# Reordering the opening of a pool-and-retention encoder block, its decay tables, its weight queue and its query and gate groups

## The diff under test

Several edits are joined: w_out is no longer cast ahead into DRAM (its last three slabs are loaded as float32 and cast in the load); hT is laid out tile by tile; the first copy of each odd block goes to VectorE; the opening issues the first tile's groups and each norm a step earlier; the decay tables become a generator, stepped twice per pool group, with two temporaries; the shift products get a ring of four slots, and seven of their sixteen steps stand between the passes; the query and gate groups of a head are interleaved. The second norm writes tile 2 of h2 in place instead of through DRAM.

```diff
-    NWS = 3
+    NWS = 0
...
-    hT = ar.at(o_hT, (KC, S), BF16)
+    hT = [ar.at(o_hT + t * 16384, (KC, 512), BF16) for t in range(4)]
...
-            if half == 0:
+            if half == 0 and m % 2 == 0:
                 sc.op("act", lambda e, o=o, i_=i_: e.activation(out=o, in_=i_, func=AF.Copy), writes=[PB[bank], B_hTa[m]])
             else:
-                sc.op("dve", lambda e, o=o, i_=i_: e.tensor_copy(out=o, in_=i_), writes=[PB[bank], B_hTb[m]])
+                sc.op("dve", lambda e, o=o, i_=i_: e.tensor_copy(out=o, in_=i_), writes=[PB[bank], B_hTb[m] if half else B_hTa[m]])
...
-        wr = [B_T, B_rt[0]]
+        def tmp():
+            i = ttc[0] % 2
+            ttc[0] += 1
+            return ttmps[i], B_rt[i]
+
         for h in range(NH):
...
-            sc.op("act", lambda e, h=h: e.activation(out=DmT[:, h, :], in_=ttmp, func=AF.Exp), reads=[B_rt[0]], writes=[B_T, B_tabm])
+            sc.op("act", lambda e, h=h, tt_=tt_: e.activation(out=DmT[:, h, :], in_=tt_, func=AF.Exp), reads=[Bt], writes=[B_tabm])
+            yield
...
-    ring_in = Ring([W0, W1, A0, W0,
-                    W1, A0, W0, A0,
-                    W1, W0, A0, W0,
+    ring_in = Ring([W0, W1, A0, W1,
+                    A0, W0, W1, A0,
+                    W0, W1, A0, W0,
                     W1, A0, W0, W1,
                     A0, W0, W1, A0])
     ring_ada = Ring([sW[2], sA[1]])
+    kva, kvb = slot("kva", o_KV0), slot("kvb", o_KV0 + 8192)
+    ring_sh = Ring([sW[2], sA[1], kva, kvb, sW[2], sA[1], kva, sW[2]])
...
-            if 8 <= win_n[0] < 8 + NWS:
-                precast_out(win_n[0] - 8)
...
-    def alternate(ga, gb):
-        live = [ga, gb]
+    def alternate(ga, gb, lead=0, on_first=None):
+        for _ in range(lead):
+            next(ga)
+            yield
+        live = [gb, ga] if lead else [ga, gb]
         while live:
             for g in list(live):
                 for _ in range(2):
...
-            ada_loaded.append(ring_ada.load(w_ada[v * 8 + cb]))
+            ada_loaded.append(ring_sh.load(w_ada[v * 8 + cb]))
...
     units_a = [(3, 0), (3, 1), (2, 0), (2, 1)]
-    for t in range(4):
+    def norm_ahead(m):
+        next(p1[m])
+        if m + 4 < NCH:
+            xload(m + 4)
+
+    scale_tile(0)
+    pool_group(3, 0, 0)
+    pool_group(3, 1, 0)
+    norm_ahead(4)
+    pool_group(2, 0, 0)
+    norm_ahead(5)
+    next(p1[4], None)
+    pool_group(2, 1, 0)
+    for m in (5, 6, 7):
+        norm_ahead(m + 1)
+        next(p1[m], None)
+    for t in range(1, 4):
         scale_tile(t)
         for q_, (gi, fc) in enumerate(units_a):
             m = (t + 1) * 4 + q_
-            if m < NCH:
-                next(p1[m])
-            pool_group(gi, fc, t)
+            if m + 1 < NCH:
+                norm_ahead(m + 1)
             if m < NCH:
                 next(p1[m], None)
-                if m + 4 < NCH:
-                    xload(m + 4)
+            pool_group(gi, fc, t)
             if t == 3 and q_ == 0:
-                win = pool_win(3, 0)
-                drain(win)
+                drain(pool_win(3, 0))
         if t == 2:
             small_loads()
+            for _ in range(4):
+                ada_load()
             prefetch_in(3)
-            ada_load()
-            ada_load()
-    tables()
-    cs_load()
-    cs_load()
-    prefetch_in(5)
+    tabs = tables()
+    prefetch_in(4)
+    for _ in range(7):
+        mod_step()
...
     for q_, (gi, fc) in enumerate(units_b):
         for tt in range(4):
             flush()
-            mod_step()
+            if (tt % 2 == 0 or q_ == 0) and mstate[0] < 8:
+                mod_step()
+            if (q_, tt) == (0, 3):
+                sc.dma("sp", sc.dsem("dcin"), c_in, crow.partition_broadcast(128), writes=[B_cin])
             pool_group(gi, fc, tt)
             next(sa_, None)
             if tt % 2 == 0:
                 next(sa_, None)
+            next(tabs, None)
+            next(tabs, None)
+            if (q_, tt) == (2, 2):
+                drain(tabs)
+                cs_load()
+                cs_load()
...
+    for t in range(2):
+        shift_tile(t)
     sc.op("act", lambda e: e.activation(out=c_bc, in_=c_in, func=AF.Silu), reads=[B_cin], writes=[B_cbc])
     for _ in range(3):
         lane_load()
-    for t in range(4):
+    for t in range(2, 4):
         shift_tile(t)
...
-        run_producer(rope_steps(("q", h), qT, B_qR, B_qT), bc, 1.0)
-        prefetch_in(pos + 6)
         ocons = outs(h)
-        run_producer(g_steps(h), chain_gens(bc, ocons), 0.625)
+        run_producer(alternate(rope_steps(("q", h), qT, B_qR, B_qT), g_steps(h), 4, lambda p_=pos: prefetch_in(p_ + 6)), chain_gens(bc, ocons), 0.8125)
...
-        if i < 8 - NWS:
-            sc.dma("pool", d_, flat, w_out[i], writes=[B_])
-        else:
-            sc.dma("pool", d_, flat, wsc[i - (8 - NWS)], reads=[B_wsc[i - (8 - NWS)]], writes=[B_])
+        sc.dma("pool", d_, flat, w_out[i], writes=[B_])
...
-                    d_ = not live[0] and m - 1 >= 12
+                    d_ = not live[0] and m - 1 >= 8
...
-        if m == 12:
-            reload_h2(2)
```

More of the change, by code:

```diff
@@ L254, in build_nc @@
     B_cat = [Buf(f"cat{i}") for i in range(8)]
-    d_pre = [sc.dsem(f"dprecast{i}") for i in range(NWS)]
     d_pred = sc.dsem("dprecastd")
-    def precast_out(i):
-        sc.dma("pool", d_pre[i], wsc[i], w_out[8 - NWS + i], writes=[B_wsc[i]])
     def precast_down(i):
@@ L419, in build_nc @@
     B_junk = Buf("junk", o_X + 12288, 4096)
-    hT = ar.at(o_hT, (KC, S), BF16)
+    hT = [ar.at(o_hT + t * 16384, (KC, 512), BF16) for t in range(4)]
     B_hTa = [Buf(f"hTa{m}") for m in range(NCH)]
     B_hTb = [Buf(f"hTb{m}") for m in range(NCH)]
-    B_ht = [[Buf(f"ht{t}_{kc}", o_hT + kc * 4096 + t * 1024, 1024) for kc in range(KC)] for t in range(4)]
+    B_ht = [[Buf(f"ht{t}_{kc}", o_hT + t * 16384 + kc * 1024, 1024) for kc in range(KC)] for t in range(4)]
     NXT = 4
@@ L461, in p1_gen @@
             sc.op("pe", fn, reads=[Bx, B_small], writes=[PB[bank]])
-            o = hT[:, half * 8:(half + 1) * 8, m * 128:(m + 1) * 128]
+            o = hT[m // 4][:, half * 8:(half + 1) * 8, (m % 4) * 128:(m % 4) * 128 + 128]
             i_ = PT[half].rearrange("p (a b) -> p a b", b=128)
-            if half == 0:
+            if half == 0 and m % 2 == 0:
                 sc.op("act", lambda e, o=o, i_=i_: e.activation(out=o, in_=i_, func=AF.Copy), writes=[PB[bank], B_hTa[m]])
             else:
-                sc.op("dve", lambda e, o=o, i_=i_: e.tensor_copy(out=o, in_=i_), writes=[PB[bank], B_hTb[m]])
+                sc.op("dve", lambda e, o=o, i_=i_: e.tensor_copy(out=o, in_=i_), writes=[PB[bank], B_hTb[m] if half else B_hTa[m]])
     def xload(m, reads=()):
@@ L499, in scale_tile @@
         for kc in range(KC):
-            t_ = hT[:, kc, t * 512:(t + 1) * 512]
+            t_ = hT[t][:, kc, :]
             rd = [B_ab1] + (B_hTa if kc < 8 else B_hTb)[t * 4:t * 4 + 4]
@@ L584, in build_nc @@
     B_cm = Buf("cm", o_CS, 2112)
-    ttmp = rt[0][:, 0:128]
+    B_kd = Buf("kd")
+    ttmps = [rt[i][:, 0:128] for i in range(2)]
+    ttc = [0]
     def small_loads():
@@ L609, in tables @@
-            for w_, (row, l_) in enumerate(((rF, lf), (rB, lb))):
-                sc.op("dve", lambda e, row=row, l_=l_: e.tensor_scalar(out=ttmp, in0=row, scalar1=l_, scalar2=LN16, op0=ALU.mult, op1=ALU.add),
-                      reads=[B_cm], writes=wr)
-                sc.op("act", lambda e, h=h, w_=w_: e.activation(out=rowfb[:, h, w_, :], in_=ttmp, func=AF.Exp), reads=[B_rt[0]], writes=[B_T, B_tabm])
-            for w_, (col, l_) in enumerate(((cF, lf), (cB, lb))):
-                sc.op("dve", lambda e, col=col, l_=l_: e.tensor_tensor(out=ttmp[:, 0:1], in0=col, in1=l_, op=ALU.mult), reads=[B_cm], writes=wr)
-                sc.op("act", lambda e, h=h, w_=w_: e.activation(out=kd[:, 4 * w_ + h:4 * w_ + h + 1], in_=ttmp[:, 0:1], func=AF.Exp), reads=[B_rt[0]], writes=[B_T])
@@ L616, in build_nc @@
-    rdT = [B_T, B_tabm]
+            tt_, Bt = tmp()
+            sc.op("dve", lambda e, lf=lf, tt_=tt_: e.tensor_scalar(out=tt_, in0=Am, scalar1=lf, scalar2=LN16, op0=ALU.mult, op1=ALU.add),
+                  reads=[B_cm, B_T], writes=[Bt])
+            sc.op("dve", lambda e, lb=lb, tt_=tt_: e.scalar_tensor_tensor(out=tt_, in0=Bm, scalar=lb, in1=tt_, op0=ALU.mult, op1=ALU.add),
+                  reads=[B_cm, B_T], writes=[Bt])
+            sc.op("act", lambda e, h=h, tt_=tt_: e.activation(out=DmT[:, h, :], in_=tt_, func=AF.Exp), reads=[Bt], writes=[B_tabm])
@@ new lines, in tables @@
+            yield
+            for w_, (row, l_) in enumerate(((rF, lf), (rB, lb))):
+                tt_, Bt = tmp()
+                sc.op("dve", lambda e, row=row, l_=l_, tt_=tt_: e.tensor_scalar(out=tt_, in0=row, scalar1=l_, scalar2=LN16, op0=ALU.mult, op1=ALU.add),
+                      reads=[B_cm, B_T], writes=[Bt])
```

(25 more changed lines are left out.)

## The program it belongs to

```python
# B=8 (one per core), S=2048, D=2048, 4 pool groups and 4 heads of 256, D_FF=5632
sh1, sc1, g1, sh2, sc2, g2 = split(silu(c) @ w_ada + b_ada, 6)
h = rmsnorm(x, norm1_g) * (1.0 + sc1) + sh1
proj = h @ w_in                         # [pool 1024 | q 1024 | k 1024 | v 1024 | g 1024]
pooled = multi_scale_pool(u_pool)       # window mean (2/4/8/16) minus the token itself
pool_out = einsum('bsgc,gcd->bsgd', pooled, pool_w) * pool_scale
qh, kh = rotary(q) * dh**-0.5, rotary(k)
# both directions, chunks of 128: scores*decay @ v, plus the carried state;
# the decay tables are exp(distance * log_gamma), log_gamma = -exp(ret_decay)
ret = retention(qh, kh, vh, lg_f) + flip(retention(flip(qh), flip(kh), flip(vh), lg_b))
ret = ret * rsqrt(mean(ret * ret, -1) + EPS)
x = x + g1 * (concat([pool_out, silu(g) * ret]) @ w_out)
h2 = rmsnorm(x, norm2_g) * (1.0 + sc2) + sh2
x = x + g2 * ((silu(h2 @ w_gate) * (h2 @ w_up)) @ w_down)
return rmsnorm(x, final_g)
```

## Baseline

| what | value |
|---|---|
| time, median of 3 | 3034.22 us |
| profiled execution, its own time | 3038.96 us |
| span of its slowest core (core 7) | 3037.4 us |
| PE (TensorE) busy | 2832.2 us, 93% |
| DVE (VectorE) busy | 981.9 us, 32% |
| ACT (ScalarE) busy | 650.3 us, 21% |
| share of the chain that ended last: PE / DVE / DMA / issue | 79% / 9% / 3% / 3% |

### One profiled run, no edit

How to read it: one execution, slowest core, us unless ns; L and a number is a source line. 1 busy time by engine, 2 the same in 40 slices (tenths; PEclk the granted TensorE clock), 3 DMA queues, 4 the chain that set the end, 5 groups by cost and what they waited for, 6 DMA issues and landing times.

```text
span 3037.4 us, 38737 instructions; the slowest of 8 cores (3027.3 to 3037.4 us)
## 1 busy us (share of the span) xinstructions
PE 2832.2 (93%) x14544; PEld 1387.2 (46%) x14544; DVE 981.9 (32%) x1786; ACT 650.3 (21%) x1246; POOL 152.7 (5%) x275
## 2 busy tenths in 40 slices
PE   4668689999999999999999999999999999999997
PEld 2334446564655444444444444444444444444443
DVE  1353766777746554111111111111101012121212
ACT  2532225353545433100000000000010001000000
POOL 0001100000000000000000000000000000000010
PEclk8889899999999999999999999999999999999998
DMA  9667387746355579756363363353441575959582
GB/s 180 186 113 137 79 137 134 137 92 132 82 118 185 169 233 201 140 99 108 64 111 73 63 115 77 63 107 73 81 90 47 188 264 166 324 173 319 171 261 102
DMA packets 86089, 425.02 MB, mean 140 GB/s; under 512 B 10416, under 2 KB 18736, under 8 KB 47536
## 3 DMA queue, kind: packets, MB, share of 16 engines
q0 software_dynamic: 39248, 244.86, 40.5%
q1 hardware_dynamic: 46656, 177.67, 17.5%
HBM read 501.66 MB, written 96.47 MB: 197 GB/s over the span
## 4 chain that ended last, share of the span: by engine, by line
PE 79%; DVE 9%; DMA 3%; issue 3%; ACT 2%; another core or an unknown queue 2%; DVEq 0%; SPq 0%; ACTq 0%; POOL 0%; POOLq 0%
PE ps L1333 40%; PE ps L1454 19%; PE ps L655 10%; PE ps L1165 3%; PE ps L768 2%; PE ps L1465 1%; DMA arena<-x 1%; DMA arena<-cs 1%; DVE arena L1219 1%; DVE arena L385 1%; DVE arena L687 1%; PE ps L892 1%; DMA arena<-wsc 1%; ACT arena L447 1%
## 5 line engine op out<-in xcount | busy, mean ns | idle before, releaser
L1333 PE MATMUL ps<-arena 128*128 128x512 bf16 x5632 | 1216.1, 379 | 0.9 <-ACT arena L408 0.9
L1333 PEld LDWEIGHTS ps<-arena 128*128 128x128 bf16 x5632 | 550.9, 98 | 664.8 <-issue 1.1
L1454 PE MATMUL ps<-arena 128*128 128x512 bf16 x2640 | 570.0, 379 | 0.0
L655 PE MATMUL ps<-arena 128*128 128x512 bf16 x2048 | 478.9, 390 | 23.9 <-ACT arena L503 16.7
L1339 DVE TENSOR_TENSOR arena<-ps,arena 128x512 bf16<-128x512 f32 x176 | 121.7, 692 | 1046.1 <-PE ps L1333 1022.4
L1454 PEld LDWEIGHTS ps<-arena 128*128 128x128 bf16 x2640 | 258.3, 98 | 311.5
L1337 ACT ACTIVATE arena<-ps 128x512 f32<-128x512 f32 x176 | 105.1, 598 | 1079.7 <-PE ps L1333 1079.6
L655 PEld LDWEIGHTS ps<-arena 128*128 128x128 bf16 x2048 | 200.2, 100 | 257.9 <-issue 52.1
L1165 PE MATMUL ps<-arena 128*128 128x512 bf16 x1024 | 229.1, 380 | 0.6 <-DMA arena<-wsc 0.6
L1408 DVE TENSOR_TENSOR arena<-ps,arena 128x512 f32<-128x512 f32 x64 | 43.9, 687 | 413.8 <-PE ps L1454 399.1
L385 DVE SCALAR_TENSOR_TENSOR arena<-arena 128x1024 bf16<-128x1024 bf16 x128 | 155.9, 1218 | 6.4 <-DMA arena<-w_ada 3.7
(11 more groups left out here) (116 smaller groups left out, 1500.2 us busy)
## 6 DMA issues: line engine op xcount, KB each, us to landing
arena<-wsc POOLq DMA_DIRECT2D x83, 1024.0 KB, 6.8
arena<-x SPq DMA_DIRECT2D x32, 1024.0 KB, 10.1
arena<-w_ada POOLq DMA_DIRECT2D x24, 1024.0 KB, 11.9
arena<-w_ada POOLq DMA_DIRECT2D x48, 512.0 KB, 6.7
arena<-w_gate POOLq DMA_DIRECT2D x22, 1024.0 KB, 16.5
arena<-w_up POOLq DMA_DIRECT2D x22, 1024.0 KB, 16.5
actd<-arena SPq DMA_DIRECT2D x88, 256.0 KB, 3.7
arena<-w_in POOLq DMA_DIRECT2D x20, 1024.0 KB, 14.4
```

The lines of the kernel that those rows point to most:

```text
L655: ins = e.matmul(PS[bank][:, :], lhsT=slab[:, kc, fc * 128:(fc + 1) * 128], rhs=hT[:, kc, tt * 512:(tt + 1) * 512], start=(kc == 0), stop= ...
L1333: ins = e.matmul(PS[bank][:, :].rearrange("p (a b) -> p a b", b=128), lhsT=slab[:, kc, jj * 128:(jj + 1) * 128], rhs=h2T[tt][:, :, kc, :], ...
L1454: ins = e.matmul(PS[bo + m][:, :], lhsT=chv[:, a, m * 128:(m + 1) * 128], rhs=slab[:, a, :], start=(j == 0), stop=(j == NFC - 1))
```

## Timing with the edit

New time over old: 0.9892, so faster.

The changed kernel takes 3004.03 us in the median of its timed runs, against 3034.26 us for the kernel before; the ratio is 0.9892 (95% interval 0.9869 to 0.9916). The forecast was 2993 us, with 2970 to 3011 us as its range.

A forecast was written before the change was run, and what follows sets the result against it. TensorE was taken to be held up by short ScalarE and VectorE chains in the first 310 us and the heads, nearly always busy behind 1190 us. 14 + 17 + 3 + 7 + 8 - 6 - 2 = 41 us gave 2993 us, range 2970 to 3011.

The forecast's parts named there:

- The tables: Between the passes: decay tables as a stream between groups leave TensorE's path, 17 us, and about 3 more from the clock.
- The clock term: Stretch holding the decay tables, at clock 0.71: about 3 us won, since full stretches keep 0.99.
- The opening: Up to 520 us: norms one step ahead and half the copies on VectorE save about 14 of 25.6 us waits.
- The shift of the first tiles: At the last pool groups: the shift can run while they still do, so its 7.2 us wait goes; 7 summed.
- The heads: Four heads: alternating query and gate groups, and no early w_out cast beside the 19.86 us cs wait, save 8 us.
- The adaLN slabs ahead of the input slabs in the queue: Second pass: four adaLN slabs queued ahead of the third and fourth input slabs can delay its weights, about 6 us lost.
- The last w_out slabs in float32: Output projection weights: last slabs, whose loads take 21.16 us of the chain, now read as float32, 2 us lost.
- The case for a slower kernel: Queue order starves second pass by some 30 us, float32 slabs stall output projection by 20: 3045 us; chance of slower 0.03.
- the forecast's own gains: Opening 14, tables 17 and clock 3, shift 7, heads 8 us, before the losses of 6 and 2 us.

## Afterwards

### Why the forecast held its range, and where its sum was wrong

**The main cause.** Spans are given here as the median over the cores whose mean granted clock was at least 0.975 ("undisturbed"), since a pair of cores with a lower clock moves the time of a single run by more than 10 us. The kernel went from 3034.26 to 3004.03 us, and the largest part of that came from the decay tables, which left the path between the two passes of the pool groups. There, one small copy of a row of the adaLN products (a mod row) stood in ScalarE's program order behind a chain of some 45 table operations that ScalarE and VectorE handed to each other, and TensorE waited 16.67 us for it; now a few table operations follow each pool group. With the stream of tables as the only change to the kernel before, the undisturbed cores end 14.6 us earlier (3015.0 against 3029.6 us); with the tables in one go as the only thing put back into the changed kernel they end 12.2 us later (3011.9 against 2999.7 us). That is 12 to 15 of the 30 us. The rest is made of smaller parts: the early cast of w_out taken away (some 5 us), the new order of norms and groups in the opening (3 us), the adaLN shift's first matrix products moved between the passes (3.5 us), and the shift of the first tiles (3.3 us by the trace).

**The tables, forecast 17 us for the wait and 3 us for the clock.** The mechanism was right; the size was 12 to 15 us. With the stream alone, the waits of 16.67 and 0.86 us around the mod row became 1.21 and 3.15 us, 13.2 us less, as the next product now waits for VectorE's sum behind other work. The clock term was too large. After the long wait one group of 16 matmuls took 5.39 us instead of 3.63, and with the row ahead of it (0.98 instead of 0.57 us) 2.2 us were lost; but after the new wait of 3.15 us a product took 3.52 us instead of 1.91, so only some 0.6 us of the 3 were there to win. The two add up to the 13.8 us by which the stretch from the last transpose to the first head became shorter.

**The opening, forecast 14 us from norms one step ahead and copies shared with VectorE.** The waits that the forecast named went nearly as it said: for the scaled tiles from 16.7 to 12.6 us and for the norms' products from 8.9 to 0.5 us, 12.5 us in all. What it left out is that the copies moved to VectorE make the transposes wait for them, 12.2 us that were not there before. With the old order put back, the last transpose came 5.5 us later and the undisturbed span grew by 3.1 us. With the copies back on ScalarE the span was 2998.4 us beside 2999.3 us, no difference: the wait for the copies went, and waits for the norms (8.0 us) and behind ScalarE's scaling (3.8 us) came. The last transpose did come 11.5 us earlier than before, 2.3 us of it because this execution's first pool group began earlier, which the kernel before with only the tables' stream added shows too; what the new layout of the transposed tiles and the earlier queueing of the adaLN weights put into the rest was not tried.

**The shift of the first tiles, forecast 7 us from running it before the last pool groups end.** The wait went from 7.2 to 3.9 us, so 3.3 us. Setting two tiles ahead of ScalarE's table load (1.28 us) and Silu (1.91 us) removed what stood before them, but the shift still begins behind the last pool group: ScalarE's five operations on the first tile take 3.17 us and are needed before the first key group. This was read from the two traces, not tried alone.

**The heads, forecast 8 us for the interleaving of query and gate groups and for the early cast of w_out.** The stretch became 8.6 us shorter. That the size came out right is in part luck, as half of the reason was wrong: with query groups ahead of gate groups again the undisturbed span was 2999.1 us, no worse than with the interleaving. With the early cast of w_out put back beside that it was 5.1 us longer, and VectorE's wait for the rotary tables (cs) came back with 5.2 us. The 19.86 us that the forecast called a wait for cs are that load's stretch in the chain; the waits behind it were 6.2 us on VectorE and 5.8 us on TensorE. The Trainium skill says of this, on the page "DMA: Bandwidth & Descriptors", section "Issuing engines are not separate DMA queues", that transfers started by different engines end up on the same 16 DMA engines and interleave there. The traces are in line with it: the cs load was issued on SyncE's queue and the cast on GpSimd's, yet the cs load of 512 KB, which lands in 5.0 us in the median, took 19.86 us beside the cast and two input slabs. Some 2 us more of the heads' gain came with the tables' stream, which alone brought that stretch from 603.4 to 601.4 us; 1 to 2 us have no run that shows them.

**The adaLN slabs ahead of the input slabs in the queue, forecast 6 us lost.** The loss did not come: TensorE waited 0.4 us for an adaLN slab and at most 0.4 us for input weights. The old queue order was not tried alone. Tried was the place of the products: seven steps of the adaLN shift's products (four products and three of their rows) now stand between the passes, and with them spread over the second pass again the undisturbed span was 3.5 us longer. A wait of up to 1.81 us for the weights showed there on five of eight cores, 0.85 us in the mean, but the last core to end had none; seven cores waited 2.3 to 4.8 us for a row whose copy stood behind other work of ScalarE. So what the products' place is worth is measured, and that landing weights are the reason is not shown.

**The last w_out slabs in float32, forecast 2 us lost.** TensorE waited 2.1 us for them instead of 0.6 us; about right.

**The sum.** Put back one at a time on the undisturbed cores, the parts give 12.2 (tables) + 3.1 (order) - 0.6 (interleaving) + 5.1 (early cast) + 3.5 (products between the passes) - 0.9 (copies) = 22.4 us, and 3.3 us by the trace for the shift make 25.7 of 29.9 us. Parts put back alone need not add up to the whole, as the tables show (12.2 us put back, 14.6 us on their own), and some 4 us are unassigned. The forecast's 41 us were too much by 11, above all in the tables (20 for 12 to 15 us), the opening (14 for 3 us that a run shows) and the shift (7 for 3 us). That the time still lies in the range owes something to luck, as the 6 us of loss that never came stood against these. The case for a slower kernel, 30 us lost on the second pass's weights and 20 on the float32 slabs, was priced at 3045 us; with the forecast's own gains of 49 us it comes to 3035 us, and the two waits were 0.4 and 2.1 us.

### What to carry to other kernels

A wait of a busy engine is not won whole when the next wait of the same chain shows behind it: here 16.67 us taken away brought a new one of 3.15 us, and 12.5 us taken from the transposes' and tiles' waits brought 12.2 us for the copies. Ask of each small operation what stands before it in its engine's program order; here one copy of 0.4 us behind a batch of table work cost more than any other of the edits brought. When several edits are joined, take each back alone before keeping it: the copies and the interleaving brought nothing. And when such a run gives the figure that was expected, look whether the wait that was named is the one that grew: with the products spread out it was 0.85 us of 3.5. Where cores differ, compare them one by one; a core that lacks the supposed cause and is slow all the same speaks against it.

### What the runs showed of the hardware

The granted clock has a steady step below full speed that often strikes a pair of cores. The stretches of two cores in one execution of the kernel with the query groups first (columns: PE, PEld, DVE, ACT, POOL busy, granted clock, DMA share, GB/s), core 0 and then core 4:

```profile
core 0 of [0, 1, 2, 3, 4, 5, 6, 7], span 3001.1 us
...
200.00:220.00 20.00, 19.30 (x104) 9.53 (x104) 11.31 (x23) 8.41 (x22) 0.53 (x1) 1.00 0.96 187
...
260.00:280.00 20.00, 18.17 (x85) 8.21 (x84) 10.85 (x43) 4.61 (x8) 0.57 (x1) 1.00 0.68 132
...
330.00:340.00 10.00, 9.95 (x63) 5.98 (x61) 6.28 (x7) 0.93 (x2) 0.53 (x1) 1.00 0.52 111
```

```profile
core 4 of [0, 1, 2, 3, 4, 5, 6, 7], span 3010.0 us
...
200.00:220.00 20.00, 20.00 (x88) 9.04 (x86) 9.04 (x23) 8.34 (x20) 0.19 (x1) 0.81 0.96 192
...
260.00:280.00 20.00, 20.00 (x79) 8.46 (x78) 6.02 (x25) 3.35 (x8) 1.62 (x3) 0.81 0.80 157
...
330.00:340.00 10.00, 10.00 (x63) 6.66 (x62) 3.63 (x7) 3.91 (x6) 0.53 (x1) 0.81 0.74 159
```

At 0.81 a group of 16 matmuls takes 4.38 us instead of 3.63 us. From about 199 to 370 us no 10 us of cores 4 and 5 had a granted clock above 0.81, and from 370 us on it was 1.00 again; they ended at 3010.0 and 3009.7 us, while 6 and 7 of the same die ended at 2999.3 and 2998.3 us. The Trainium skill describes a peak-current limit at 13/16 of the clock, 81.2%, that takes a whole die ("TensorE: Matmul & The Clock Gate", Part 1: The HAM clock gate). The level agrees with the 0.81 of the trace; here it took a pair of cores, not the die, and the other cores ran most of the kernel at 1.00. In one timed run of the changed kernel all four cores of a die were low, with mean clocks of 0.889 to 0.896 and spans of 3215.8 to 3275.9 us, while those of the other die ended at 2994.6 to 2999.3 us. It came in the kernel before too: over 19 of its runs on one chip 20 of 152 core spans had a mean clock under 0.975, with a median of 3046.3 us against 3029.6 us for the others. How often it comes differs between kernels on one chip: 34 of 72 core spans with the tables in one go again, 17 of 40 with the old order of the opening, 8 of 24 with the query groups first, 6 of 56 with the tables' stream alone. What sets it off was not tried, and no gain or loss above is drawn from it; but it moves the time of the slowest core by more than most of the edits do.

The second surprise is how long a row of tiny operations across three engines takes: each product of 1.91 us, with the row's copy, its turn through TensorE and the sum, takes 3.6 to 3.8 us from one to the next (starts at 179.82, 183.59, 187.22, 190.84 us), of which 1.1 to 1.3 us are TensorE's waits.
